# A hybrid decoder step on eight cores: constants between the first weight loads, one dependency per chunk of normed rows, the last norm on two engines, cache copies outside the mixer

## The chip, the cores and the metric

The kernel runs on the 8 cores of one Trainium2 chip. The cores share nothing but the memory system: each takes one of 8 prompts of 2048 tokens and 4 of 32 sample tokens through the whole layer, with the same weights. A core has five instruction queues that run side by side and meet only at semaphores: TensorE (PE; PEld is its weight load), VectorE (DVE), ScalarE (ACT), GpSimd (POOL) and SyncE (SP). SP and POOL also issue the DMAs. The metric is the device time of the slowest core in microseconds.

## What is computed

One layer over x of width 1024, for prompt and sample rows alike:

```
x += 0.5 * SwiGLU(RMSNorm(x))                 # FFN 1, inner width 2816
h  = RMSNorm(x);  z = h @ w_in
A  = dilated sliding-window attention, 3 groups x 4 heads x 128
B  = gated recurrence (HGRN2), 4 heads, state 128 x 128
C  = 4-head cross attention into 256 memory tokens (keys, values from RMSNorm(mem))
x += (sum of sigmoid(gate) * (branch @ w_branch)) @ w_out
x += 0.5 * SwiGLU(RMSNorm(x))                 # FFN 2
y  = RMSNorm(x)
```

Returned besides y are the prompt's keys and values, the states, and the key and value caches of the sample rows, shifted by one row. That shift is a plain copy of device memory to device memory: 44 MB in 168 pieces of at most 128 rows (256 KB). It touches no engine but SP, which issues it.

## The kernel before

The 2052 rows of a core lie transposed (channels on the 128 partitions, 8 chunks of 128 channels, rows along the free dimension) and are cut into five tiles, `ti` 0 to 4, of 416, 416, 416, 416 and 388 rows. Every matmul of a tile is 128x128 weights by 416 rows.

A small planner (`Prog`) keeps for each engine a list of instructions in program order and adds a semaphore wait where an instruction reads or writes what another engine or a DMA last touched, as told by `Dep` objects. A `Dep` stands for a whole thing: `dx[ti]` for all 8 chunks of x of a tile, `dh[ti]` for all 8 chunks of the normed h of a tile, `dact[si]` for the inner activations of a tile. `overlay(new, old)` makes the next user of `new` wait for all users of `old`, where both lie in the same memory. Each engine runs its list strictly in order, so a wait also holds up all that is queued behind it.

The stages, in order:

- **Start** (lines 1198 to 1223, `paced` L1205). `paced` issues the first loads alternately: x of tile 0 in two halves (SP), the gate and up weights of block `jj` 0 (POOL), then tile 1, block 1, tile 2, block 2, tiles 3 and 4. Each waits for the DMA two places before it in the list `flight`. As the first gate half is listed under the dependency that the up half then overwrites, a load that waits on either half waits on the up half. After all of these POOL runs `consts()` (L289): masks, an identity and the like, 18 small POOL instructions that use the memory of the inner activations as scratch, so `overlay(dact, [dt_])` makes the first writer of an activation (DVE, L424) wait for them.
- **FFN 1** (`ffn`, L441; `ffn_gu`, L412; `ffn_down`, L427). Two halves: tiles 0 to 2, then 3 and 4. In each, 11 blocks of 256 inner channels: gate and up matmuls (L419) into two PSUM banks for each of two 128-channel slices `j2`, Silu on ACT (L423), the product on DVE (L424). Then 8 output chunks (L432, L438). A ring of three weight buffers loads two blocks ahead. The norm of a tile: squares on ACT (L323), a ones-matmul (L326), Ln and Exp on ACT (L331, L332), then 8 chunks on DVE (`napply`, L338). The order of the first steps is tile 0 and 1 with block 0, tile 0 and 1 with block 1, tile 2 with blocks 0 and 1.
- **Mixer** (`mixer`, L1287). 12 attention units of 16 steps (`gt` 0 to 191); each step holds one attention tile, a part of the next unit's projection (L583) and one piece of a background chain: the recurrence, then `mem_all` (L906), whose rest is run out at the start of the last unit, then `att_sample` (L1059, the sample rows' attention; 12 loads `kvg`). In `mem_all`, `mem_tok` (L962) stores memory keys and values through a staging ring of two buffers (pmk, pmv), and `mem_sample` reads `kvm`, four loads in a ring of two. `issue_bulk` sends one cache copy every third step from SP.
- **Merge**, output projection, **FFN 2** as FFN 1, with the final norm: tiles 0 to 2 during the second half, tile 3 in the middle of the last output chunk (`mid2`), tile 4 after it (`after2`), three of its eight chunks on POOL (L336), all under one dependency `dx[4]`.

In `ffn`, one cache copy is issued for each step of the first half with `jj` of at least 1 (30 copies in each FFN); the merge issues 40, the mixer 64, and what is left goes at the end of FFN 2's first half.

Of the kernel before, what the change touches and what calls it, by code (L numbers as in the profile page):

```python
# [7 lines left out]
ALU = mybir.AluOpType  # L8
# [142 lines left out]
T = 2048  # L151
# [43 lines left out]
def build_nc():  # L195
# [41 lines left out]
    dh = [Dep(f"h{i}") for i in range(NG)]  # L237
# [51 lines left out]
    def consts():  # L289
# [22 lines left out]
        overlay(dact, [dt_])  # L312
# [28 lines left out]
    def to_h(ti, c):  # L341
        return hT[:, c, GT[ti]:GT[ti] + G[ti]], dh[ti]

    def to_x(ti, c):
        return xv(ti)[:, c, :], dx[ti]
# [66 lines left out]
    def ffn_gu(wb, j2, jj, si, ti, act, dact):  # L412
        n, t0 = G[ti], GT[ti]
        j = jj * 2 + j2
        pg = psF.next(); pu = psF.next()
        for p_, o, k in ((pg, 0, 0), (pu, 2048, 1)):
            wv = wb.t[:, o:o + 2048].rearrange("p (c n) -> p c n", c=8)
            for c in range(8):
                P.op(PE, lambda e, c=c, wv=wv, p_=p_: e.matmul(p_.t[:, :n], lhsT=wv[:, c, j2 * 128:(j2 + 1) * 128], rhs=hT[:, c, t0:t0 + n],  # L419
                                                             start=(c == 0), stop=(c == 7)),  # L420
                     reads=[wb.ds[k], dh[ti]], writes=[p_.d])
        sg = f32r.next()
        P.op(ACT, lambda e: e.activation(out=sg.t[:, :n], in_=pg.t[:, :n], func=AF.Silu), reads=[pg.d], writes=[sg.d])  # L423
        P.op(DVE, lambda e: e.tensor_tensor(out=act[:, j, si * 416:si * 416 + n], in0=pu.t[:, :n], in1=sg.t[:, :n], op=ALU.mult),  # L424
             reads=[pu.d, sg.d], writes=[dact[si]])
# [15 lines left out]
    def ffn(wgu, wd, steps, hooks, after, mid=lambda hf, ti, dp: None):  # L441
# [131 lines left out]
    def att_proj(s, g, si):  # L573
# [93 lines left out]
    def dh_of(t0, n):  # L667
        return [dh[i] for i in range(NG) if GT[i] < t0 + n and t0 < GT[i] + G[i]]
# [104 lines left out]
    def hg_sample_gates(h, wb, wq, wf):  # L773
        pb = psB.next()
        cluster(pb, NS, wq, T, [wb.d, dh[4]])
# [245 lines left out]
    def mem_sample(b):  # L1021
# [27 lines left out]
        if b + 2 < NS:  # L1049
            load_kvm(b + 2)  # L1050
# [431 lines left out]
```

How the kernel before makes its waits and increments, by code:

```python
                def body(e):  # L136
                    for rec in self.ops[eng_name]:
                        for s, k in rec["waits"]:
                            e.wait_ge(sems[s], semval[s][k])
                        inst = rec["fn"](e)
                        if rec["sig"]:
                            inst.then_inc(sems[rec["stream"]], 16 if rec["dma"] else 1)
```

## Time and profile before

| | us |
|---|---|
| median of 3 runs | 2071.93 |
| the three runs | 1987.12, 2071.93, 2167.87 |
| the profiled execution, its own time | 1987.51 |
| span of its slowest core (core 6) | 1985.9 |
| spans of the eight cores | 1975.3 to 1985.9 |

The profile is of the slowest core of that one execution. Times in it run from the core's first instruction. It has a page of totals and, for any stretch, several views: busy time of each engine in stretches with the granted clock of TensorE (1.00 is 2.4 GHz, 0.50 is 1.2 GHz), instructions in order of time, waits summed by who waited for whom, and the chain of work that ended last. "Landing" is the time from the issue of a DMA to its completion.

### The profile page before, as it was taken

To read this page: it belongs to the slowest core of one execution; us is meant where nothing else is said; L and a number is where in the kernel's file an instruction comes from. 1 tells how busy PE (TensorE), PEld (TensorE's weight loads), DVE (VectorE), ACT (ScalarE), POOL (GpSimd) and SP (SyncE) were. 2 spreads that over 40 slices of the span, in tenths; PEclk is the share of its full clock that TensorE was granted. 3 is DMA by queue.
4 is the path that set the end of the run, shared out by engine and by line. 5 is a ranking of instruction groups with operands and counts; after the bars stand their busy time and mean duration, and the time that the engine had idled before them with its cause. 6 is when DMAs were issued, how large, how long until landed. Compare 5 with 4: busy or idle time off the path is not lost.

```text
span 1985.9 us, 32963 instructions; the slowest of 8 cores (1975.3 to 1985.9 us)
## 1 busy us (share of the span) xinstructions
PE 1817.8 (92%) x11247; PEld 1034.9 (52%) x11247; DVE 778.5 (39%) x1629; ACT 675.3 (34%) x1433; POOL 104.1 (5%) x205
## 2 busy tenths in 40 slices
PE   2699999999998989888978869999999999999995
PEld 1355555555545555555545435555545555555553
DVE  1332211322255766667644444444464222113322
ACT  3233100332265666476344532222243111003321
POOL 1000000100000000000000100000000000001000
PEclk8799999999998999998799969999999999999998
DMA  6275434974552525334535656423314454345652
GB/s 163 89 131 103 97 69 76 201 125 76 119 107 66 116 51 113 75 70 117 116 79 127 124 93 170 102 63 87 70 68 95 107 108 116 70 79 124 130 115 90
DMA packets 48595, 203.32 MB, mean 102 GB/s; under 512 B 7600, under 2 KB 16432, under 8 KB 42288
## 3 DMA queue, kind: packets, MB, share of 16 engines
q0 software_dynamic: 25632, 108.01, 32.9%
q1 hardware_dynamic: 22800, 93.20, 14.5%
q8 instruction: 95, 1.56, 0.3%
q14 instruction: 68, 0.56, 0.1%
HBM read 278.93 MB, written 74.24 MB: 178 GB/s over the span
## 4 chain that ended last, share of the span: by engine, by line
PE 82%; DVE 5%; ACT 5%; issue 4%; DMA 3%; POOL 0%; ACTq 0%; DVEq 0%; SPq 0%; POOLq 0%
PE ps L419 31%; PE ps L432 15%; PE ps L583 11%; PE ps L1123 8%; PE ps L1126 4%; PE ps L664 2%; PE ps L326 2%; PE ps L724 1%; DMA R<-x_t 1%; PE ps L1189 1%; DVE hT L338 1%; DMA WB<-w1gu 1%; ACT bfr L323 1%; DMA R<-kvm 1%; DVE R L338 1%
## 5 line engine op out<-in xcount | busy, mean ns | idle before, releaser
L419 PE MATMUL ps<-hT,WB 128*128 128x416 bf16 (+1 forms) x3520 | 626.5, 339 | 40.5 <-DVE hT L338 40.5
L419 PEld LDWEIGHTS ps<-hT,WB 128*128 128x128 bf16 x3520 | 345.1, 98 | 312.9 <-issue 48.9
L424 DVE TENSOR_TENSOR R<-ps,f32r 128x416 bf16<-128x416 f32 (+1 forms) x220 | 128.8, 585 | 465.8 <-PE ps L419 331.6
L432 PE MATMUL ps<-R,WB 128*128 128x416 bf16 (+1 forms) x1760 | 310.4, 337 | 0.0
L423 ACT ACTIVATE f32r<-ps 128x416 f32<-128x416 f32 (+1 forms) x220 | 112.6, 512 | 580.5 <-PE ps L419 549.3
L583 PE MATMUL ps<-hT,WB 128*128 128x416 bf16 (+1 forms) x1320 | 264.1, 351 | 7.3 <-ACT R L644 6.5
L432 PEld LDWEIGHTS ps<-R,WB 128*128 128x128 bf16 x1760 | 172.1, 98 | 133.3
L1123 PE MATMUL ps<-hT,WB 128*128 128x416 bf16 (+1 forms) x960 | 189.1, 340 | 2.8 <-ACT R L1129 1.5
L583 PEld LDWEIGHTS ps<-hT,WB 128*128 128x128 bf16 x1320 | 128.1, 101 | 109.3 <-issue 24.4
L323 ACT ACTIVATE bfr<-R 128x416 bf16<-128x416 f32 (+4 forms) x185 | 98.0, 543 | 199.5 <-DVE R L438 113.1
L438 DVE SCALAR_TENSOR_TENSOR R<-ps,R 128x416 f32<-128x416 f32 x80 | 46.8, 585 | 255.7 <-PE ps L432 179.0
L1123 PEld LDWEIGHTS ps<-hT,WB 128*128 128x128 bf16 x960 | 94.2, 98 | 77.9 <-issue 6.4
L1126 PE MATMUL ps<-R,WB 128*128 128x416 bf16 (+1 forms) x480 | 103.9, 339 | 0.9 <-DVE R L655 0.9
L646 DVE TENSOR_TENSOR R<-ps,R 128x256 f32<-128x256 f32 x128 | 78.4, 612 | 39.1 <-PE ps L615 27.8
L338 DVE SCALAR_TENSOR_TENSOR hT<-R,vec,f32r 128x416 bf16<-128x416 f32 (+1 forms) x120 | 77.1, 643 | 41.4 <-ACT f32r L332 34.0
L326 PE MATMUL ps<-bfr,cbf 128*128 128x416 bf16 (+4 forms) x185 | 60.4, 348 | 35.5 <-ACT bfr L323 30.4
L621 ACT ACTIVATE R<-ps 128x128 bf16<-128x128 f32 (+1 forms) x192 | 66.1, 346 | 42.7 <-PE ps L615 17.0
L622 DVE TENSOR_TENSOR R<-R,cbf 128x128 bf16<-128x128 bf16 (+1 forms) x192 | 49.9, 260 | 61.9 <-ACT R L621 60.3
L1129 ACT ACTIVATE f32r<-ps 128x416 f32<-128x416 f32 (+1 forms) x68 | 34.8, 512 | 107.6 <-PE ps L1123 107.6
L1126 PEld LDWEIGHTS ps<-R,WB 128*128 128x128 bf16 x480 | 47.1, 98 | 38.6 <-issue 2.9
L1130 DVE TENSOR_TENSOR f32r<-ps,f32r 128x416 f32<-128x416 f32 (+1 forms) x68 | 39.8, 586 | 69.5 <-PE ps L1126 69.5
L547 ACT CAST R<-ps 128x416 bf16<-128x416 f32 (+1 forms) x96 | 48.1, 501 | 49.6 <-PE ps L583 28.2
(198 smaller groups left out, 1703.8 us busy)
## 6 DMA issues: line engine op xcount, KB each, us to landing
WB<-w1gu POOLq DMA_DIRECT2D x44, 512.0 KB, 8.8
WB<-w2gu POOLq DMA_DIRECT2D x44, 512.0 KB, 6.9
sw2v<-cw2v SPq DMA_DIRECT2D x60, 256.0 KB, 5.3
sw2k<-cw2k SPq DMA_DIRECT2D x60, 256.0 KB, 4.7
WB<-w1d POOLq DMA_DIRECT2D x16, 704.0 KB, 7.2
WB<-w2d POOLq DMA_DIRECT2D x16, 704.0 KB, 6.3
WB<-w_mrg POOLq DMA_DIRECT2D x8, 1152.0 KB, 10.8
WB<-w_att POOLq DMA_DIRECT2D x11, 768.0 KB, 10.8
```

The lines of the kernel that those rows point to most:

```text
L323: P.op(ACT, lambda e: e.activation(out=sb.t[:, :n], in_=src, func=AF.Square, scale=scale), reads=[d_src], writes=[sb.d])
L326: P.op(PE, lambda e: e.matmul(pb.t[:, :n], lhsT=ones_b, rhs=sb.t[:, :n], start=(c == 0), stop=(c == last)), reads=[sb.d, d_one], writes=[p ...
L338: P.op(eng, lambda e: e.scalar_tensor_tensor(out=dst, in0=src, scalar=gcol[:, c:c + 1], in1=rs.t[:, :n], op0=ALU.mult, op1=ALU.mult), read ...
L419: P.op(PE, lambda e, c=c, wv=wv, p_=p_: e.matmul(p_.t[:, :n], lhsT=wv[:, c, j2 * 128:(j2 + 1) * 128], rhs=hT[:, c, t0:t0 + n], start=(c == ...
L423: P.op(ACT, lambda e: e.activation(out=sg.t[:, :n], in_=pg.t[:, :n], func=AF.Silu), reads=[pg.d], writes=[sg.d])
L424: P.op(DVE, lambda e: e.tensor_tensor(out=act[:, j, si * 416:si * 416 + n], in0=pu.t[:, :n], in1=sg.t[:, :n], op=ALU.mult), reads=[pu.d, s ...
L432: P.op(PE, lambda e, j=j: e.matmul(pd.t[:, :n], lhsT=dv[:, j, :], rhs=act[:, j, si * 416:si * 416 + n], start=(j == 0), stop=(j == NJ - 1) ...
L583: P.op(PE, lambda e, c=c, pb=pb, kidx=kidx, n=n, t0=t0: e.matmul(pb.t[:, :n], lhsT=w3[:, kidx, c, :], rhs=hT[:, c, t0:t0 + n], start=(c == ...
L621: P.op(ACT, lambda e: e.activation(out=pt.t[:, 0:w], in_=sc.t[:, 0:w], func=AF.Exp, scale=SCALE), reads=[sc.d], writes=[pt.d])
L646: P.op(DVE, lambda e: e.tensor_tensor(out=av, in0=iv, in1=av, op=ALU.add), reads=[ob.d] + da, writes=da)
L1123: P.op(PE, lambda e, c=c, pg=pg, i=i: e.matmul(pg.t[:, :n], lhsT=gv[:, c, i, :], rhs=hT[:, c, t0:t0 + n], start=(c == 0), stop=(c == 7)), ...
L1126: P.op(PE, lambda e, c=c, pbr=pbr, bv=bv, br=br: e.matmul(pbr.t[:, :n], lhsT=bv[:, c, :], rhs=br[:, c, t0:t0 + n], start=(c == 0), stop=(c ...
```

## The change

1. `consts()` is called in the start loop right after the first weight block's two loads are issued, and no longer after all loads.
2. `paced` waits for the DMA three places before (the first three wait for none).
3. `dh[ti]` becomes eight dependencies, one for each chunk of normed rows; each matmul waits for its own chunk.
4. For the first block of tiles 0, 1 and 2 in FFN 1 (`fresh`), the four matmul groups (gate and up of both slices) run side by side: chunk 0 of all four, then chunk 1, and so on.
5. The final norm's output gets a dependency for each chunk (`dy`), tile 3's chunks are also split between DVE and POOL (three of eight on POOL), and tile 3's eight chunks are emitted behind the last residual addition instead of before it; its Ln and Exp stay where they were.
6. Cache copies: none in the mixer, two for each FFN step with `jj` of at least 2 (54 in each FFN), the rest (20) at the end of FFN 2's first half; the merge's 40 stay.
7. `kvm` gets a ring of four, all four loads are issued at once after the memory keys and values, behind the staging ring's last use. `kvg` loses two buffers: eight loads are issued at the start of the last unit, the last four as buffers come free; `att_sample` starts four steps later and does two samples a step.

```diff
-    dh = [Dep(f"h{i}") for i in range(NG)]
+    dh = [[Dep(f"h{i}_{c}") for c in range(8)] for i in range(NG)]
...
     def to_x(ti, c):
-        return xv(ti)[:, c, :], dx[ti]
+        dy[ti, c] = Dep()
+        overlay([dy[ti, c]], [dx[ti]])
+        return xv(ti)[:, c, :], dy[ti, c]
...
         nfin(pb, n, rs)
+        if POOL in engs:
+            yield
         for c in range(8):
...
-    def ffn_gu(wb, j2, jj, si, ti, act, dact):
+    def ffn_gu(wb, j2s, jj, si, ti, act, dact):
         n, t0 = G[ti], GT[ti]
...
+        todo = [(j2, o, k, psF.next()) for j2 in j2s for o, k in ((0, 0), (2048, 1))]
+        lead = todo if len(j2s) > 1 else ()
+
+        def mm(j2, o, k, p_, c):
             wv = wb.t[:, o:o + 2048].rearrange("p (c n) -> p c n", c=8)
+            P.op(PE, lambda e: e.matmul(p_.t[:, :n], lhsT=wv[:, c, j2 * 128:(j2 + 1) * 128], rhs=hT[:, c, t0:t0 + n],
+                                        start=(c == 0), stop=(c == 7)),
+                 reads=[wb.ds[k], dh[ti][c]], writes=[p_.d])
+        if lead:
             for c in range(8):
...
+                for t_ in todo:
+                    mm(*t_, c)
...
-                for j2 in range(2):
-                    hooks(hf, jj, ti, j2)
-                    ffn_gu(wbs[jj], j2, jj, groups.index(ti), ti, acts[hf], dacts[hf])
-                if hf == 0 and jj >= 1:
-                    issue_bulk(1, [dact0[0]])
+                for j2s in ((0, 1),) if (jj, ti) in fresh[hf] else ((0,), (1,)):
+                    hooks(hf, jj, ti, j2s[0])
+                    ffn_gu(wbs[jj], j2s, jj, groups.index(ti), ti, acts[hf], dacts[hf])
+                if hf == 0 and jj >= 2:
+                    issue_bulk(2, [dact0[0]])
...
-    kvm_r = Ring([Buf(r1a(60800 + i * 4096, 4096)) for i in range(2)])
-    kvg_m = [Buf(r1a(68992 + i * 2048, 2048)) for i in range(2)]
+    kvm_r = Ring([Buf(r1a(60800 + i * 4096, 4096)) for i in range(4)])
...
-        overlay([b.d for b in kvm_r.bufs], [d_memT])
+        overlay([b.d for b in kvm_r.bufs], [d_memT] + [b.d for b in mst_r.bufs])
...
-        load_kvm(0)
-        load_kvm(1)
+        for b in range(NS):
+            load_kvm(b)
...
         for i in range(12):
-            yield
+            if i % 2 == 0:
+                yield
             att_sample_one(i, kvg_b.pop(i), qs_b, pts, ob)
-            if i + 10 < 12:
-                load_kvg(i + 10)
+            if i + 8 < 12:
+                load_kvg(i + 8)
...
-        P.dma(q, fn, reads=[snap(flight[-2])] if len(flight) > 1 else [], writes=writes, **kw)
+        P.dma(q, fn, reads=[snap(flight[-3])] if len(flight) > 2 else [], writes=writes, **kw)
...
         pre_w.append(wb)
+        if i == 0:
+            consts()
     for ti in (3, 4):
         paced(SP, lambda e, ti=ti: e.dma_start(out=xv(ti).rearrange("p c n -> p (c n)"), in_=x_t[ti]), [dx[ti]])
-    consts()
...
-    ffn(w1gu, w1d, steps(first), hooks1, after1)
+    ffn(w1gu, w1d, steps(first), hooks1, after1, fresh=([(0, 0), (0, 1), (0, 2)], []))
...
-                    bg = att_sample()
+                    bg = chain(delay(4), att_sample())
...
-            if gt % 3 == 0:
-                issue_bulk(1, [asets[(u + 1) % 2]["dq"]])
-            if gt == 168:
-                for i in range(2):
-                    load_kvg(i)
...
         if (ti, dp) == (4, 7):
-            run(fsq[4].end(gfi, to_x, ydone, mix))
-
-    mix = (DVE, POOL, DVE, POOL, DVE, DVE, POOL, DVE)
+            for _ in fin3[0]:
+                pass
+            run(fsq[4].end(gfi, to_x, ydone, mix[4]))
+
+    mix = {3: (DVE, POOL, DVE, DVE, POOL, DVE, POOL, DVE), 4: (POOL, DVE, DVE, POOL, DVE, POOL, DVE, DVE)}
+    fin3 = []
 
     def mid2(hf, ti, dp):
         if hf == 1 and (ti, dp) == (4, 7):
-            return lambda: run(fsq[3].end(gfi, to_x, ydone))
+            def go():
+                fin3.append(fsq[3].end(gfi, to_x, ydone, mix[3]))
+                next(fin3[0])
+            return go
```

## Rows read from the trace of the kernel before

**Rows 1.** Page, busy time of an engine, share of the span, instructions
```profile
PE 1817.8 (92%) x11247; PEld 1034.9 (52%) x11247; DVE 778.5 (39%) x1629; ACT 675.3 (34%) x1433; POOL 104.1 (5%) x205
```
**Rows 2.** Stretches: us, busy PE PEld DVE ACT POOL (instructions), granted clock, DMA share, GB/s
```profile
300.00:400.00 100.00, 100.00 (x579) 56.33 (x578) 22.94 (x39) 17.78 (x32) 10.03 (x19) 1.00 0.73 142
1100.00:1200.00 100.00, 76.55 (x580) 44.45 (x578) 49.37 (x122) 47.34 (x115) 7.95 (x15) 0.85 0.65 122
```
**Rows 3.** Instructions in time order, first 105 us: start, busy us, what [idle before <-releaser]
```profile
21.12 8.37 PE L419 MATMUL ps<-hT,WB 128*128 128x416 bf16 x32 [7.54 <-DVE hT L338]
...
28.18 0.52 ACT L423 ACTIVATE f32r<-ps 128x416 f32<-128x416 f32 x1 [2.24 <-PE ps L419]
...
34.76 0.55 ACT L332 ACTIVATE f32r<-f32r 128x416 f32<-128x416 f32 x1
...
44.57 0.65 POOL L292 MEMSET cst<- 128x640 f32 x1
...
52.31 1.29 DVE L424 TENSOR_TENSOR R<-ps,f32r 128x416 bf16<-128x416 f32 x2 [31.33 <-POOL cbf L310]
...
53.51 5.93 DVE L338 SCALAR_TENSOR_TENSOR hT<-R,vec,f32r 128x416 bf16<-128x416 f32 x8
...
59.59 13.55 PE L419 MATMUL ps<-hT,WB 128*128 128x416 bf16 x64 [26.90 <-DVE hT L338]
...
87.67 17.56 PE L419 MATMUL ps<-hT,WB 128*128 128x416 bf16 x89 [6.05 <-DVE hT L338]
```
**Rows 4.** Chain that ended last, start: start, us, what
```profile
11.43 7.86 DMA WB<-w1gu
...
27.81 7.71 DMA WB<-w1gu
```
**Rows 5.** A stretch of 1 us in the start, columns as in group 2
```profile
19.00:20.00 1.00, 0.00 (x0) 0.00 (x0) 0.90 (x2) 0.00 (x0) 0.00 (x0) 1.00 0.00 0
```
**Rows 6.** Instructions in time order, ACT, then PE, at the memory keys' store
```profile
1058.87 0.58 ACT L968 COPY R<-ps 128x512 f32<-128x512 f32 x1 [8.60 <-DMA pmk<-R]
...
1059.87 2.59 PE L583 MATMUL ps<-hT,WB 128*128 128x416 bf16 x7 [6.54 <-ACT R L644]
```
**Rows 7.** DMAs of tile pmk (two stores)
```profile
DMA to landing us min/median/max: 2.3/6.8/11.3
```
**Rows 8.** Chain that ended last, end of the mixer
```profile
1110.29 12.20 DMA R<-kvm
```
**Rows 9.** Instructions in time order, PE, at the same place
```profile
1122.73 0.34 PE L1029 MATMUL ps<-R 128*128 128x1 bf16 x8 [2.31 <-DMA R<-kvm]
```
**Rows 10.** Instructions in time order, ACT, sample attention in the last unit
```profile
1168.44 0.17 ACT L1100 ACTIVATE R<-ps 128x4 bf16<-128x4 f32 x1
...
1169.70 0.18 ACT L1100 ACTIVATE R<-ps 128x4 bf16<-128x4 f32 x1
```
**Rows 11.** DMAs of tile kvg (12 loads)
```profile
DMA to landing us min/median/max: 4.6/8.9/22.2
```
**Rows 12.** Instructions in time order, the end
```profile
1962.01 1.80 PE L432 MATMUL ps<-R,WB 128*128 128x388 bf16 x10
...
1963.63 5.95 DVE L338 SCALAR_TENSOR_TENSOR R<-R,vec,f32r 128x416 f32<-128x416 f32 x8 [3.08 <-ACT f32r L332]
...
1972.70 0.62 DVE L338 SCALAR_TENSOR_TENSOR R<-R,vec,f32r 128x388 f32<-128x388 f32 x1 [2.65 <-ACT f32r L332]
...
1973.53 1.00 POOL L336 TENSOR_TENSOR R<-R,f32r 128x388 f32<-128x388 f32 x1 [32.29 <-DVE R L338]
...
1979.46 0.62 DVE L338 SCALAR_TENSOR_TENSOR R<-R,vec,f32r 128x388 f32<-128x388 f32 x1 [1.25 <-POOL R L336]
```
**Rows 13.** Page, DMA queue of SP: packets, MB, share of 16 engines' span
```profile
q1 hardware_dynamic: 22800, 93.20, 14.5%
```
**Rows 14.** Instructions in time order, POOL, FFN 2: a block's load
```profile
1617.92 0.53 POOL L408 DMA_DIRECT2D WB<-w2gu  x1 [15.83 <-PE ps L419]
```
**Rows 15.** DMA issues in 300 to 400: count, KB each, median us to landing
```profile
WB<-w1gu POOLq DMA_DIRECT2D x14, 512.0 KB, 12.6
```

More of the change, by code:

```diff
@@ L311, in consts @@
         P.op(POOL, lambda e: e.memset(vec[:, 57:64], 0.0), writes=[dc])
-        overlay(dact, [dt_])
+        overlay(dact0 + dact1, [dt_])
     def consts_lb():
@@ L410, in load_gu @@
         return wb
-    def ffn_gu(wb, j2, jj, si, ti, act, dact):
+    def ffn_gu(wb, j2s, jj, si, ti, act, dact):
         n, t0 = G[ti], GT[ti]
-        j = jj * 2 + j2
-        pg = psF.next(); pu = psF.next()
-        for p_, o, k in ((pg, 0, 0), (pu, 2048, 1)):
+        todo = [(j2, o, k, psF.next()) for j2 in j2s for o, k in ((0, 0), (2048, 1))]
+        lead = todo if len(j2s) > 1 else ()
+        def mm(j2, o, k, p_, c):
             wv = wb.t[:, o:o + 2048].rearrange("p (c n) -> p c n", c=8)
+            P.op(PE, lambda e: e.matmul(p_.t[:, :n], lhsT=wv[:, c, j2 * 128:(j2 + 1) * 128], rhs=hT[:, c, t0:t0 + n],
+                                        start=(c == 0), stop=(c == 7)),
+                 reads=[wb.ds[k], dh[ti][c]], writes=[p_.d])
+        if lead:
             for c in range(8):
[L419 to L425, printed above, removed]
+                for t_ in todo:
+                    mm(*t_, c)
+        for i, j2 in enumerate(j2s):
+            for t_ in () if lead else todo:
+                for c in range(8):
+                    mm(*t_, c)
+            pg, pu = todo[2 * i][3], todo[2 * i + 1][3]
+            j = jj * 2 + j2
+            sg = f32r.next()
+            P.op(ACT, lambda e, sg=sg, pg=pg: e.activation(out=sg.t[:, :n], in_=pg.t[:, :n], func=AF.Silu), reads=[pg.d], writes=[sg.d])
+            P.op(DVE, lambda e, sg=sg, pu=pu, j=j: e.tensor_tensor(out=act[:, j, si * 416:si * 416 + n], in0=pu.t[:, :n], in1=sg.t[:, :n], op=ALU.mult),
+                 reads=[pu.d, sg.d], writes=[dact[si]])
     def ffn_down(wb, dp, si, ti, act, dact, mid=None):
@@ L439, in ffn_down, with ffn @@
              reads=[pd.d, dx[ti]], writes=[dx[ti]])
-    def ffn(wgu, wd, steps, hooks, after, mid=lambda hf, ti, dp: None):
+    def ffn(wgu, wd, steps, hooks, after, mid=lambda hf, ti, dp: None, fresh=((), ())):
         for hf, groups in enumerate(HALF):
@@ L667, in dh_of @@
     def dh_of(t0, n):
-        return [dh[i] for i in range(NG) if GT[i] < t0 + n and t0 < GT[i] + G[i]]
+        return [d for i in range(NG) for d in dh[i] if GT[i] < t0 + n and t0 < GT[i] + G[i]]
     def delay(k):
@@ L1364, in after2 @@
         fsq[ti].chunk(dp)
-        if ti == 4 and mix[dp] == POOL:
-            xc = xv(4)[:, dp, :]
-            P.op(DVE, lambda e: e.tensor_scalar(out=xc, in0=xc, scalar1=gfi[:, dp:dp + 1], scalar2=None, op0=ALU.mult), reads=[dx[4], d_vec], writes=[dx[4]])
+        if ti in mix and mix[ti][dp] == POOL:
+            xc = xv(ti)[:, dp, :]
+            P.op(DVE, lambda e: e.tensor_scalar(out=xc, in0=xc, scalar1=gfi[:, dp:dp + 1], scalar2=None, op0=ALU.mult), reads=[dx[ti], d_vec], writes=[dx[ti]])
         if (ti, dp) == (4, 7):
-            run(fsq[4].end(gfi, to_x, ydone, mix))
-    mix = (DVE, POOL, DVE, POOL, DVE, DVE, POOL, DVE)
+            for _ in fin3[0]:
[3 more added lines that the diff above has]
+    fin3 = []
     def mid2(hf, ti, dp):
         if hf == 1 and (ti, dp) == (4, 7):
-            return lambda: run(fsq[3].end(gfi, to_x, ydone))
+            def go():
+                fin3.append(fsq[3].end(gfi, to_x, ydone, mix[3]))
+                next(fin3[0])
+            return go
     nf = norms_then([0, 1, 2], gfi, to_x, ydone)
```

27 lines of the change are left out of this document (13 added, 14 removed).

## The prediction

> **What bounds the kernel now.** I read the page's totals first, then the busy time by stretches, then, where PE was not busy, its waits and the instructions in order of time. PE is busy 92% of the span [rows 1]. In the FFNs and the merge it has no gap: from 300 to 400 it is busy 100.00 of 100 us at the full clock, while DMA is busy 0.73 of the time [rows 2]. There only less matmul work would help, and the change removes none. The time to win lies in the stretches where PE waits: the start, the mixer (from 1100 to 1200 only 76.55 us busy, at a granted clock of 0.85, that is, partly at 1.2 GHz [rows 2]) and the end.
>
> In the first 100 us PE waits 40.5 us in three places for the same thing, normed chunks from DVE: 7.54, 26.90 and 6.05 us [rows 3]. The long one is not a slow norm. Tile 1's scale is ready on ACT at 34.76 + 0.55 = 35.31. But DVE stands before two products (L424) queued ahead of the norm, and these wait 31.33 us for POOL: the constants, which POOL begins only at 44.57, behind the last paced load, have their scratch in the memory that the products write [rows 3]. So a job of under 8 us (44.57 to 52.31), started late, holds DVE, and DVE holds PE until 59.59.
>
> **The start.** Moved behind the first weight block, the constants run while the norm of tile 0 does, and end near 20, well before the first product near 27. Then tile 1's norm starts at 35.31, its chunks come every 5.93 / 8 = 0.74 us, and with a dependency for each chunk PE starts at 36.1 instead of 59.59: 23.5 gained. PE starts there at the lower clock in both kernels, and while it does, four matmuls a chunk take longer than 0.74, so DVE doesn't hold it back. Next late would be the weights of block 1, needed 8.37 after 36.1 [rows 3]; they were there at 27.81 + 7.71 = 35.5 in this trace [rows 4] and now start earlier.
>
> At tile 2 PE waited 6.05 for all eight chunks [rows 3]. Now it waits for one, 0.74: 5.3 gained. Behind that pause 89 matmuls took 17.56 us, against 0.173 each (100 us / 579 in 300 to 400 [rows 2]) or 15.4: the clock had fallen, and 2.2 comes back if the pause is gone. Four matmuls at full clock are 0.69 against a chunk every 0.74: 0.4 lost. The first wait, 7.54, gives little: the interleaved order needs the up weights at once, and they land at 11.43 + 7.86 = 19.3 [rows 4]; all four groups then end together, and the two Silus, one after the other, stand ahead of tile 1's squares on ACT as the Silu at 28.18 does now. I take 0. Sum of the start: -30.6.
>
> Three loads in flight instead of two should close holes: from 19 to 20 DMA moves nothing [rows 5], as the next x waits for the landing at 19.3. But the first x now shares the engines with a weight half, which can make tile 0's norm late by 2 or 3 us; the weights come earlier by about as much. Bounds: the four groups start at 19.3 and take 8.37 as now, ending at 27.7, and tile 1 comes near 38 (-28, and -25 if the clock stays low longer); or the norm comes 1 to 2 earlier (-33).
>
> **The mixer.** Two waits go. The fourth key and value piece waits 8.60 on ACT for a store (pmk) to leave its staging buffer, and PE loses 6.54 and then some at the lower clock [rows 6]. Of the two stores one took 2.3, this one 11.3 [rows 7]: in the code's order a cache copy stands just ahead of it on SP, and POOL issues the queries' weights, two `kvm` and two `kvg` loads at the same time. After the change only the weights are left beside it. If it lands in 2.3, all 8.60 goes; if it shares with the weight load, about 5 or 6 us remain, and 3 is gained. Nearer to its sibling: -7.0 (bounds -3 and -9).
>
> The `kvm` wait shows how the chain misleads: it has 12.20 us of DMA there [rows 8], but that is the flight of the load; PE worked through most of it and waited 2.31 [rows 9]. So -2.3 (0 to -3), not -12. The four loads now wait on POOL for the last store, but the first is read only ten steps on, and behind them POOL's list holds nothing until the last unit.
>
> In the last unit `att_sample` did one sample a step, each 1.26 us behind the last (1168.44 to 1169.70 [rows 10]), 15.1 in all. Two in a step save only the second one's share of the tile, and come later; the steps before run without them. I count 13 for the pairs and 2 or 3 more for the plain steps: +1.0. The last four `kvg` loads are issued as the first samples finish, four steps, about 8.6 us, ahead of their use, against a median landing of 8.9 [rows 11]: bounds -4 and +7.
>
> The copies themselves cost the mixer nothing I can find: neither ACT, DVE nor PE waits there for a DMA but in the two places above. Taking them out is worth 0 in itself (bounds +2 and -8, the second if they slow what the trace doesn't name). Where they go: each FFN block of three tiles takes 15.83 + 1.07 = 16.9 us [rows 14], and gets six copies instead of three. By SP's queue a MB costs 14.5% of 1985.9 / 93.20 = 3.1 us of all engines [rows 13], so six are 4.9 us (estimate) instead of 2.4. What hides it: a block's load is issued two blocks, 33.7 us, ahead of use. Where DMA was fullest, in 300 to 400, it landed after 12.6 and PE stayed 100% busy [rows 2, 15]. I take 0.
>
> **The end.** PE's last matmuls end at 1963.8, but the last residual addition stands on DVE behind tile 3's eight chunks (1963.63 + 5.95) and starts at 1969.5. After it tile 4's norm begins at 1972.70 and, as all chunks write one dependency, DVE and POOL take turns: the last ends at 1980.1, and the span 5.8 later [rows 12]. Now the addition goes first, at 1963.9, and the scale of tile 4 is ready 5.6 earlier, at 1967.1. If DVE and POOL run side by side, DVE's ten chunks end near 1972; but then 3.3 MB of y leave from 1965.4 on, 10.2 us at 3.1 a MB, so they drain near 1975.6 and only 5.8 is gained. If the two engines exclude each other, ten chunks of 0.62 to 0.66 and six of 1.00 with their gaps take 13.8 from 1963.6: end at 1977.4, 2.7 gained. No row has both at work. I take the middle, -4.3.
> The Trainium skill has a rule that speaks against this part ("SBUF — State Buffer", section "SBUF: two separate sides"): VectorE with two SBUF inputs and GpSimd reading SBUF share one read port, held for a whole instruction, the other blocked. Both instructions here are of that kind. By it the end gives 2.7, and the sum would be 1946 instead of 1944.
>
> **Sum.** -30.6 - 7.0 - 2.3 + 1.0 - 4.3 = -43.2: the span 1985.9 becomes 1942.7, and the profiled execution's 1987.5 becomes 1944.3. That execution agrees with the lowest of the three times shown; their median, 2071.9, is 84 above it, and no row of this profile explains that. The forecast is for an execution like the profiled one; its ratio is 0.978.
>
> **Rivals.**
> - *A new wait in the last unit.* The four late `kvg` loads land behind the merge's first weights, which now are queued ahead of them on POOL. One landing of 22.2 was seen [rows 11]; less 8.6 of cover that is 13.6, and the time 1958. Against it: those weights wait only for the memory queries to end, before the first sample.
> - *A slower first norm.* The first x lands 3 later, the four groups wait for the up weights, tile 1's norm slips: with the clock low longer, the start gives 22 to 25 instead of 30.6, 1950 to 1953.
> - *The copies mattered more.* Without them the mixer's pauses, and the spells at 1.2 GHz behind them, shrink; 8 to 15 more, 1929 to 1936. Against it: the pauses I followed hang on ACT and DVE work.
> - *Engines that exclude each other at the end*: by the 13.8 above, 1946. About 0.5, as no row has them together; it stays inside the forecast's range. The Trainium skill's page named above is why it is listed.
> - *The other side: weights late in the FFNs.* Doubled copies delay the loads. It decides where a load takes over 33.7 us; to end over 2% slower each of the 18 blocks must lose (40 + 43) / 18 = 4.6 us, so land after 38, three times the 12.6 of the fullest stretch: 2027 and more.
> - *The change moves the wait only*: DVE freed at 27, but tile 1's data or scale later than shown. As the scale was ready at 35.31 in this very trace, I give this nothing apart.
>
> **Chances.** Forecast (1934 to 1955, holding the exclusion or not) 0.61; new wait 0.13; slower norm 0.11; copies mattered 0.11; weights late 0.04. The range 1930 to 1960 leaves out the far half of the copies' case, the weights and little of the new wait. Two per cent, about what a measurement of this kernel can tell from no change, lies at 1947.8, just above the forecast. Faster by over 2%: seven tenths of the forecast's 0.61 (0.43), the copies' 0.11, a fifth of the new wait's and slower norm's 0.24 (0.05), together 0.59; slower 0.04; within, 0.37.
>
> **What would show it.** Right: the constants end near 20, PE's second block of matmuls starts near 36, no pause at tile 2; ACT's wait for pmk under 3; no wait for `kvm`; the last residual addition right behind the last matmul. Wrong: PE waiting for w1gu or w2gu; `kvg` as a releaser in the last unit; PE starting tile 1 after 40; POOL and DVE taking turns at the end would cost 1.6 of it.

## The result and the profile after

The changed kernel takes 1953.14 us (median of 4 executions, 1952.38 to 2227.22); the kernel before, run beside it, 2029.52 (1985.88 to 2167.87). Some executions of either kernel were disturbed on one die, as were cores 4 to 7 in the profile of the second experiment: the ratios leave such executions out, and that profile is read on cores 0 to 3. The ratio after to before is **0.9834, interval 0.981 to 0.9858**: 1.7% faster, and a gain of two per cent lies just outside the interval. The forecast was 1944, with a gain of over 2% the likelier; the time lies in the range of 1930 to 1960, some 5 us short of that gain.

The profiled execution took 1953.68; its slowest core is 7, no longer 6. The spans of the cores, with their granted clocks:

```profile
core 1: 1941.0 us, clock 0.972
...
core 6: 1943.1 us, clock 0.971
core 7: 1952.1 us, clock 0.967
```

For every stage I take the first and the last start of one line's matmuls on each core, as the view of one line gives them. On core 7 of the changed kernel (columns: count, ns min/median/max, first and last start, forms):

```profile
L599 PE MATMUL ps<-hT,WB x1320: 324/339/554, 550.9 to 1077.5; 128*128 128x416 bf16 x150, 128*128 128x388 bf16 x39
L599 PE MATMUL ps<-hT,R x120: 325/339/339, 505.5 to 533.4; 128*128 128x416 bf16 x96, 128*128 128x388 bf16 x24
...
L1203 PE MATMUL ps<-R,WB x320: 325/339/339, 1400.2 to 1466.9; 128*128 128x416 bf16 x128, 128*128 128x388 bf16 x32
```

So core 7's start lasts 505.5, its mixer 1077.5 - 505.5 = 572.0, its output projection 66.7. Means over the eight cores, in us (the names in front are those of the experiments below):

| kernel | start, to the first projection | mixer, to the last projection | to the last merge gate | output projection | from there to the end | span, mean |
|---|---|---|---|---|---|---|
| before | 531.9 | 570.6 | 320.3 | 69.6 | 487.6 | 1980.9 |
| **after** | **504.5** | **568.2** | **320.2** | **66.7** | **485.5** | **1945.8** |
| e_consts | 516.5 | 570.7 | 321.3 | 69.7 | 487.6 | 1966.4 |
| before, cores 0 to 3 | 531.2 | 569.9 | 320.4 | 69.6 | 487.6 | 1979.5 |
| e_chunk, cores 0 to 3 | 526.8 | 569.2 | 319.6 | 66.6 | 487.2 | 1970.2 |
| e_nofresh | 510.4 | 566.3 | 319.9 | 66.7 | 485.5 | 1949.7 |
| e_start | 506.5 | 568.6 | 320.1 | 66.7 | 486.0 | 1948.7 |
| e_wmq | 504.2 | 568.9 | 320.1 | 66.7 | 485.6 | 1946.3 |
| e_wmq2 | 504.7 | 569.5 | 320.7 | 66.7 | 485.6 | 1948.0 |
| e_mst | 505.1 | 560.1 | 320.2 | 66.8 | 485.8 | 1938.8 |
| e_bulk | 504.1 | 567.1 | 320.2 | 66.6 | 485.3 | 1944.2 |
| e_dy | 504.8 | 568.1 | 320.5 | 66.7 | 480.4 | 1941.2 |
| e_dve | 504.2 | 568.3 | 320.1 | 66.7 | 478.6 | 1938.7 |
| e_best | 505.1 | 560.3 | 320.2 | 66.8 | 478.8 | 1932.0 |
| e_all | 507.7 | 561.1 | 320.1 | 66.8 | 478.9 | 1935.5 |

Against before: -27.4, -2.4, -0.1, -3.0, -2.1, together -35.0. Within a kernel the mixer's column varies by up to 6.5 on either side of its mean, but the means of the kernels with the same mixer (after, e_nofresh, e_start, e_wmq, e_dy, e_dve) lie between 566.3 and 568.9; the mixer's -2.4 is hardly more than that scatter. The start varies by 2 to 6 from core to core, the output projection by 0.1, the stretch from there to the end by 2.3 or less.

**The start**, core 7, in time order (start, busy us, what, idle before):

```profile
9.76 0.65 POOL L292 MEMSET cst<- 128x640 f32 x1
...
15.18 1.87 ACT L323 ACTIVATE bfr<-R 128x416 bf16<-128x416 f32 x4 [4.46 <-DMA R<-x_t]
...
17.52 0.10 POOL L311 MEMSET vec<- 128x7 f32 x1
...
19.15 4.59 DVE L338 SCALAR_TENSOR_TENSOR hT<-R,vec,f32r 128x416 bf16<-128x416 f32 x8 [14.07 <-ACT f32r L332]
19.95 8.38 PE L425 MATMUL ps<-hT,WB 128*128 128x416 bf16 x32 [2.25 <-DVE hT L338]
...
36.98 4.59 DVE L338 SCALAR_TENSOR_TENSOR hT<-R,vec,f32r 128x416 bf16<-128x416 f32 x8 [5.83 <-ACT f32r L332]
37.78 13.63 PE L425 MATMUL ps<-hT,WB 128*128 128x416 bf16 x64 [3.52 <-DVE hT L338]
...
60.66 19.68 PE L425 MATMUL ps<-hT,WB 128*128 128x416 bf16 x111 [0.77 <-DVE hT L338]
```

The constants end at 17.6, tile 1 starts at 37.78 instead of 59.59 [rows 3], tile 2 waits 0.77 instead of 6.05. One row was not forecast: eight normed chunks take 4.59, not 5.93.

**The mixer**, core 7, at the memory keys' store (first SP's queue, then POOL, ACT and PE, each in time order):

```profile
1017.16 3.07 SPq L986 DMA_DIRECT2D pmk<-R  x2
1021.99 8.40 SPq L986 DMA_DIRECT2D pmv<-R  x2
...
1019.38 0.53 POOL L932 DMA_DIRECT2D WB<-w_mq  x1 [49.91 <-PE ps L653]
...
1029.40 0.59 ACT L983 COPY R<-ps 128x512 f32<-128x512 f32 x1 [7.03 <-DMA pmk<-R]
...
1030.41 2.93 PE L599 MATMUL ps<-hT,WB 128*128 128x416 bf16 x8 [4.97 <-ACT R L660]
```

The wait for pmk that was to go is still there: 7.03 where it was 8.60 [rows 6]; over the cores 5.9 to 8.1, mean 6.9, where it was 6.3 to 9.5, mean 7.7. The wait for `kvm` [rows 9] is gone; before, three of the eight cores had it (1.8, 2.3 and 3.0), the others none.

**The end**, core 7, DVE and then POOL in time order:

```profile
1932.61 0.56 DVE L454 SCALAR_TENSOR_TENSOR R<-ps,R 128x388 f32<-128x388 f32 x1 [3.44 <-PE ps L448]
1933.08 0.64 DVE L338 SCALAR_TENSOR_TENSOR R<-R,vec,f32r 128x416 f32<-128x416 f32 x1
1935.12 1.41 DVE L338 SCALAR_TENSOR_TENSOR R<-R,vec,f32r 128x416 f32<-128x416 f32 x2 [1.39 <-POOL R L336]
1937.89 0.65 DVE L338 SCALAR_TENSOR_TENSOR R<-R,vec,f32r 128x416 f32<-128x416 f32 x1 [1.37 <-POOL R L336]
...
1933.94 1.06 POOL L336 TENSOR_TENSOR R<-R,f32r 128x416 f32<-128x416 f32 x1 [24.14 <-ACT bfr L323]
1936.73 1.06 POOL L336 TENSOR_TENSOR R<-R,f32r 128x416 f32<-128x416 f32 x1 [1.73 <-DVE R L338]
1938.75 2.02 POOL L336 TENSOR_TENSOR R<-R,f32r 128x416 f32<-128x416 f32 x2 [0.96 <-DVE R L338]
```

The last addition stands where it was wanted, right ahead of the norm, but the two engines still take turns, one chunk at a time; the last of the 16 ends at 1947.1, 14.0 after the first began.

### The profile page after: what moved, and what is told of

The parts are those of the page before. It is cut to its first block, busy times and chain, and to the rows that moved or that the text cites. A ratio compares the mean times of both kernels' runs of the same rounds, so it can differ in the third digit from the quotient of the medians.

```text
span 1952.1 us, 32897 instructions; the slowest of 8 cores (1941.0 to 1952.1 us)
## 1 busy us (share of the span) xinstructions
PE 1815.7 (93%) x11247; PEld 1033.4 (53%) x11247; DVE 773.2 (40%) x1629; ACT 676.1 (35%) x1433; POOL 107.2 (5%) x208
## 4 chain that ended last, share of the span: by engine, by line
PE 84%; ACT 5%; DVE 5%; issue 3%; DMA 2%; POOL 0%; ACTq 0%; DVEq 0%; POOLq 0%; SPq 0%
PE ps L425 31%; PE ps L448 16%; PE ps L599 11%; PE ps L1137 8%; PE ps L1140 4%; PE ps L680 2%; PE ps L326 2%; PE ps L740 2%; PE ps L1203 1%; ACT bfr L323 1%; DMA R<-x_t 1%; PE ps L1001 1%; PE ps L631 1%; ACT R L637 0%; DMA pmk<-R 0%
## 5 line engine op out<-in xcount | busy, mean ns | idle before, releaser
L338 DVE SCALAR_TENSOR_TENSOR hT<-R,vec,f32r 128x416 bf16<-128x416 f32 (+1 forms) x120 | 70.8, 641 | 44.0 <-ACT f32r L332 44.0
```

Of the source, the lines that this page charges most:

```text
L338: P.op(eng, lambda e: e.scalar_tensor_tensor(out=dst, in0=src, scalar=gcol[:, c:c + 1], in1=rs.t[:, :n], op0=ALU.mult, op1=ALU.mult), read ...
```

## The experiments

Each has the change as its ground, but the first two, which have the kernel before. Ratios are to the kernel before, run beside them.

**e_consts, the constants alone**

```diff
         pre_w.append(wb)
+        if i == 0:
+            consts()
```

> The kernel before with one edit: the constants are built right behind the first weight block's loads. If the constants' late start alone held tile 1, its eight chunks run on DVE from 35.31 and PE starts tile 1 near 41.5 instead of 59.59: the time from the start to the first projection matmul falls by about 18 on every core, the pause of 6 at tile 2 stays, and the whole falls by about 18 (ratio 0.991). Rival, the constants now hold the issue of the second weight block on POOL by their 8 us, and PE waits there instead: the stretch falls by 10 or less. Out projection stays at 69.6 in either.

Ratio 0.9922 (0.9904 to 0.994). The start is 15.4 shorter on the mean of the cores (13.4 to 18.2 by core), where 18 was expected: core 6, whose rows gave the 18, was one of the latest before. PE on core 0:

```profile
40.67 13.64 PE L419 MATMUL ps<-hT,WB 128*128 128x416 bf16 x64 [8.81 <-DVE hT L338]
...
68.84 6.36 PE L419 MATMUL ps<-hT,WB 128*128 128x416 bf16 x25 [6.05 <-DVE hT L338]
```

Tile 1 starts at 40.67, where 41.5 was expected, and tile 2 keeps its 6.05. So the constants' late issue was what held tile 1, and it is over half of the 27.4 that the start gives.

**e_chunk, the dependencies by chunk alone**

```diff
-    dh = [Dep(f"h{i}") for i in range(NG)]
+    dh = [[Dep(f"h{i}_{c}") for c in range(8)] for i in range(NG)]
...
-    reads=[wb.ds[k], dh[ti]]
+    reads=[wb.ds[k], dh[ti][c]]
```

> The kernel before with one edit: a dependency for each chunk of normed rows. The constants stay late, so tile 1 still starts only after 52.3, but each of the three waits of the start ends at the first chunk instead of the eighth: about 5 each, together 12 to 16 off the stretch up to the first projection matmul. Theory A, the one dependency also made each DVE chunk wait for the chunk before it: the chunks fall from 0.74 to 0.57 each, and the out projection, whose last tile waits for a norm, falls from 69.6 to 66.7, the 3.0 that the changed kernel showed there. Theory B, those 3.0 came from copies moved out of the mixer or another part: the out projection stays at 69.6 and the chunks at 0.74.

Ratio 0.9942 (0.9924 to 0.996). The start gives only 4.4 of the 12 to 16. PE on core 0 shows why:

```profile
54.49 15.86 PE L419 MATMUL ps<-hT,WB 128*128 128x416 bf16 x64 [23.78 <-DVE hT L338]
...
79.59 0.34 PE L419 MATMUL ps<-hT,WB 128*128 128x416 bf16 x1 [0.77 <-DVE hT L338]
80.16 0.34 PE L419 MATMUL ps<-hT,WB 128*128 128x416 bf16 x1 [0.23 <-DVE hT L338]
```

PE starts earlier, but its first group then runs at the pace of the chunks, one matmul every 0.57, of which 0.23 is waiting: the wait is cut into pieces. What the first tile wins is lost as well, since tile 1 stands behind the constants either way (23.78). The 64 matmuls of tile 1 take 15.86 instead of the 13.55 of [rows 3]. On the other question theory A holds. In the output projection DVE takes two chunks between two additions; with the constants alone, then with the dependencies alone (core 0 of each):

```profile
1478.82 1.40 DVE L338 SCALAR_TENSOR_TENSOR hT<-R,vec,f32r 128x416 bf16<-128x416 f32 x2
```

```profile
1475.89 1.20 DVE L338 SCALAR_TENSOR_TENSOR hT<-R,vec,f32r 128x416 bf16<-128x416 f32 x2
```

and the projection takes 66.6, not 69.6. Under one dependency each chunk is a writer of the same thing as the chunk before, and the planner makes it wait for DVE's own semaphore. In [rows 3] eight chunks of 0.65 each stood one behind the other in 5.93; without that wait they overlap and take 4.59. No view listed it as a wait.

**e_nofresh, the first blocks group by group**

```diff
-    ffn(w1gu, w1d, steps(first), hooks1, after1, fresh=([(0, 0), (0, 1), (0, 2)], []))
+    ffn(w1gu, w1d, steps(first), hooks1, after1)
```

> The changed kernel with one edit: the first block of tiles 0 to 2 runs one matmul group after the other again, with the dependencies by chunk kept. If the four groups side by side only fill the chunk's rhythm of 0.57, the first group of tile 1 takes 8 x 0.57 = 4.6 instead of 8 x 0.36 = 2.9, and that of tile 2 4.6 instead of 1.4: 4 to 5 longer up to the first projection matmul, somewhat more if the clock falls in the gaps. If the order gives nothing, as the groups end together and ACT and DVE then have all their work at once, it stays within 1 of 504.5.

The start is 510.4, 5.9 longer: the first theory, a little above its 4 to 5. PE on core 1:

```profile
37.53 16.27 PE L425 MATMUL ps<-hT,WB 128*128 128x416 bf16 x64 [3.52 <-DVE hT L338]
...
63.04 0.34 PE L425 MATMUL ps<-hT,WB 128*128 128x416 bf16 x1 [0.77 <-DVE hT L338]
63.60 0.34 PE L425 MATMUL ps<-hT,WB 128*128 128x416 bf16 x1 [0.23 <-DVE hT L338]
```

The broken rhythm of e_chunk is back (16.27 against 13.63). The dependencies by chunk pay fully only with four groups side by side to fill the time between chunks. With 15.4, 4.4 and 5.9 the parts make 25.7 of 27.4; 1.7 is left for the third load in flight, which was not run alone, and for what the parts do to one another, as they were taken from two different kernels.

**e_start, the first x without weights beside it**

```diff
-        P.dma(q, fn, reads=[snap(flight[-3])] if len(flight) > 2 else [], writes=writes, **kw)
+        k = len(flight)
+        P.dma(q, fn, reads=[snap(flight[0 if k == 2 else k - 3])] if k > 1 else [], writes=writes, **kw)
```

> The changed kernel with one edit: the first gate half waits for the first half of x (it waited for nothing), so that both halves of the first x load without weights beside them. If the sharing is what made tile 0's norm late, the second half of x lands near 11 again instead of 15.1, tile 0's norm starts near 15 instead of 19, and PE's first block ends when the up weights are there; the start gives 2 to 4 (504.5 to 500.5 to 502.5). If the weights come later by as much as x comes earlier, it stays within 1 of 504.5.

Ratio 0.9825 (0.9806 to 0.9845), the start 2.0 longer than after's: neither of the two, as the weights come later by more than x comes earlier. PE on core 4 now stops for the up weights:

```profile
17.48 0.51 PE L425 MATMUL ps<-hT,WB 128*128 128x416 bf16 x1 [3.57 <-DVE hT L338]
23.12 7.88 PE L425 MATMUL ps<-hT,WB 128*128 128x416 bf16 x31 [5.14 <-DMA WB<-w1gu]
```

Tile 0's block needs all of x and both weight halves; the order only decides which is late.

**e_wmq, the queries' weights two steps later**

```diff
+        yield from delay(2)
         P.dma(POOL, lambda e: e.dma_start(out=wHI.t, in_=w_mq), writes=[wHI.d])
         for b in range(NS):
             load_kvm(b)
-        yield from delay(3)
+        yield from delay(1)
```

> The changed kernel with one edit: the load of the memory queries' weights, and the four loads of the sample's memory behind it, are issued two steps later, so that the store (pmk) that ACT waits for leaves its staging buffer without them beside it. Theory A, the store shares the DMA engines with that weight load: its landing falls from about 8 to about 2 or 3, ACT's wait for it from 5.9 to 8.1 to under 3, and the mixer gets 4 to 8 shorter, unless the later weights make a wait of their own. Theory B, the store is slow whatever runs beside it: landing and wait stay, the mixer is within 1.5 of the changed kernel's mean of 568.2.

Ratio 0.9808 (0.9776 to 0.9841). Nothing moved: the mixer is 568.9, ACT's wait for pmk 6.4 to 8.7 by core. The edit didn't do what it says. POOL on core 4:

```profile
1017.37 0.53 POOL L933 DMA_DIRECT2D WB<-w_mq  x1 [49.86 <-PE ps L653]
```

The load had long stood at the head of POOL's queue and waits for PE's last read of the buffer that it fills, the key weights; later in the list is not later in time. So this run tells nothing of the two theories, and the next one does.

**e_wmq2, the queries' weights behind the stores**

```diff
+        overlay([wHI.d], [wHI.d] + [b.d for b in mst_r.bufs])
         P.dma(POOL, lambda e: e.dma_start(out=wHI.t, in_=w_mq), writes=[wHI.d])
```

> The changed kernel with one edit: the load of the memory queries' weights waits until the last memory value has left the staging ring, so nothing of it runs beside the stores. Theory A, the store that ACT waits for shares the DMA engines with this load: its landing falls from 8.3 to 2 to 4 and ACT's wait for it from 5.9 to 8.1 to under 3; PE then waits for the late weights instead, so the time itself need not fall. Theory B, the store is slow for another reason (the ring of two alone, SP's own stores beside it): landing and wait stay as they are.

Ratio 0.9816 (0.9792 to 0.9839). Theory A. The load is issued at 1022.73, behind the stores, and on core 4 the four stores land in at most 2.7; on no core does ACT wait for pmk. But PE then waits for the weights, 6.3 to 11.1 by core, and the mixer stays at 569.5 (POOL, PE, then the landing of the two pmv stores and the two pmk stores):

```profile
1022.73 0.53 POOL L933 DMA_DIRECT2D WB<-w_mq  x1 [57.18 <-DMA pmv<-R]
...
1034.84 2.75 PE L1002 MATMUL ps<-hT,WB 128*128 128x388 bf16 x8 [10.06 <-DMA WB<-w_mq]
...
DMA to landing us min/median/max: 2.0/2.0/2.7
```

**e_mst, four staging buffers**

```diff
-    mst_r = Ring([Buf(r1a(73088 + i * 2048, 2048, F32)) for i in range(2)])
+    mst_r = Ring([Buf(r1a(68992 + i * 2048, 2048, F32)) for i in range(4)])
```

> The changed kernel with one edit: four staging buffers for the memory keys and values instead of two, so that no piece waits for a store. If that wait (5.9 to 8.1 by core) lies on PE's path with all its length, the mixer falls by 6 to 8 on every core, ratio to the changed kernel 0.9965. If the pause is covered by work that PE or ACT would wait for anyway, or the next wait (the loads of the sample's memory, POOL's queue) takes its place, it falls by under 2.

Ratio 0.9779 (0.9763 to 0.9794). The mixer falls to 560.1, by 8.1 on the mean of the cores. The stores are as slow as ever beside the weights, but neither ACT nor PE waits for them; PE on core 2 waits 2.13 for the queries' weights (PE, then the landing of the four stores):

```profile
1027.34 1.47 PE L1001 MATMUL ps<-hT,WB 128*128 128x388 bf16 x8 [2.13 <-DMA WB<-w_mq]
...
DMA to landing us min/median/max: 2.2/9.5/11.5
```

So the term that the forecast put at -7.0 was a real one, and the change simply did not collect it.

**e_bulk, the cache copies back in the mixer**

```diff
-                if hf == 0 and jj >= 2:
-                    issue_bulk(2, [dact0[0]])
+                if hf == 0 and jj >= 1:
+                    issue_bulk(1, [dact0[0]])
...
+            if gt % 3 == 0:
+                issue_bulk(1, [asets[(u + 1) % 2]["dq"]])
```

> The changed kernel with one edit: the cache copies are issued where they were before (one every third step of the mixer, one for each step of the first halves of the FFNs). The forecast's theory, that the copies cost the mixer nothing but at the wait for pmk: the mixer stays within 2 of 568.2, ACT's wait for pmk grows to between 6.3 and 9.5 as before the change, FFNs and merge stay as they are. Rival, the copies slow the mixer in places the trace doesn't name: 4 or more longer on the mean of the cores. The start and the out projection stay at 504.5 and 66.7 either way; if the out projection goes back to 69.6, the copies and not the dependencies had made it shorter.

Ratio 0.9819 (0.9792 to 0.9846); mixer 567.1, 1.1 under after's. The forecast's 0 stands, the rival of copies that mattered falls, and the out projection stays at 66.6, so the copies had no part in its 3.0. ACT's wait for pmk is 6.3 to 9.2, mean 7.6, where after has 6.9, e_dy 7.3 and e_wmq 7.4: what the copy beside the store costs, 0.2 to 0.7, is within the scatter of the cores.

**e_dy, the last chunks independent of one another**

```diff
-        dy[ti, c] = Dep()
-        overlay([dy[ti, c]], [dx[ti]])
+        if c == 0:
+            dy0[ti] = Dep()
+            overlay([dy0[ti]], [dx[ti]])
+        dy[ti, c] = Dep()
+        overlay([dy[ti, c]], [dy0[ti]])
```

> The changed kernel with one edit: the chunks of the last norm wait for all readers of x once, not each for the chunk before it. Theory A, the turns of DVE and POOL at the end come from the program's dependencies: the stretch from the last residual addition to the last chunk falls from 14.0 to about 8, chunks of both engines overlap at 0.6 and 1.0, and the end is 3 to 6 earlier. Theory B, the engines exclude each other: chunks that overlap get longer, the sum of their durations stays at 12 or more, and the end is at most 2 earlier.

Ratio 0.9789 (0.9772 to 0.9807), the end 5.1 earlier. Core 6, DVE and POOL in time order, then the chunks of either that run beside the other's (count, ns min/median/max, first and last start, forms):

```profile
1930.32 9.40 DVE L338 SCALAR_TENSOR_TENSOR R<-R,vec,f32r 128x416 f32<-128x416 f32 x10
...
1929.45 7.72 POOL L336 TENSOR_TENSOR R<-R,f32r 128x416 f32<-128x416 f32 x6 [22.41 <-ACT f32r L332]
```

```profile
L338 DVE SCALAR_TENSOR_TENSOR R<-R,vec,f32r x5: 1355/1384/1447, 1930.9 to 1936.2; 128x416 f32<-128x416 f32 x4, 128x388 f32<-128x388 f32 x1
L336 POOL TENSOR_TENSOR R<-R,f32r x5: 1344/1347/1410, 1930.5 to 1935.8; 128x388 f32<-128x388 f32 x3, 128x416 f32<-128x416 f32 x2
```

So the turns came from the program, theory A: each chunk's `overlay` took in the reads of x by the chunk before, which had been given to another engine. Without them all 16 take 10.3 instead of 14.0. But the engines are not free of each other either. Side by side a chunk takes 1.34 to 1.41 on POOL, where it took 1.00 to 1.06 in the changed kernel, and 1.36 to 1.45 on DVE instead of 0.62 to 0.65. The changed kernel itself has one such meeting, between the last chunk of tile 3 and the first of tile 4 that POOL has (core 7):

```profile
1939.77 1.00 POOL L336 TENSOR_TENSOR R<-R,f32r 128x388 f32<-128x388 f32 x1
1939.91 1.30 DVE L338 SCALAR_TENSOR_TENSOR R<-R,vec,f32r 128x416 f32<-128x416 f32 x1 [1.37 <-POOL R L336]
```

There POOL, which starts first, is not slowed, and DVE ends 0.44 after it. The Trainium skill ("SBUF — State Buffer", section "SBUF: two separate sides") says that of two such instructions the one that starts first has the shared port for the whole instruction, and the other blocks. In e_dy one chunk of each engine takes (1936.2 - 1930.9) / 4 = 1.3 together; whole chunks one behind the other would take 0.64 + 1.06 = 1.7, and at the pace that each engine keeps alone, 0.55 and 1.01 a chunk (e_dve below; two in 2.02 above), 1.6. The trace agrees that the one holds the other up for most of a chunk, and not that it does so for the whole of it. What they share in the rest no run here tells, and POOL's spans are rough in this profile.

**e_dve, all last chunks on DVE**

```diff
-    mix = {3: (DVE, POOL, DVE, DVE, POOL, DVE, POOL, DVE), 4: (POOL, DVE, DVE, POOL, DVE, POOL, DVE, DVE)}
+    mix = {3: [DVE] * 8, 4: [DVE] * 8}
```

with the edit of e_dy and, so that the last norm still comes in two steps, `if isinstance(engs, list):` for `if POOL in engs:`. With POOL's chunks go six small products by the norm's gain, which DVE did for them behind earlier additions.

> The changed kernel with two edits: the chunks of the last norm wait for all readers of x once, as in the run with that edit alone, and all sixteen chunks of the last two tiles run on DVE. Theory A, two engines side by side at a price: with both, 16 chunks took 10.3; on DVE alone 16 x 0.63 = 10.1, so the end comes out equal within 0.5 (out projection to end near 480.4), and the second engine brings nothing. Theory B, GpSimd still carries something: the end is 1 to 3 later. Against the changed kernel's 485.5 both give about 5 less, ratio to before near 0.979.

Ratio 0.9776 (0.9749 to 0.9804); the end is at 478.6, neither equal nor later but 1.8 earlier than with both engines. Core 1:

```profile
1931.19 8.85 DVE L338 SCALAR_TENSOR_TENSOR R<-R,vec,f32r 128x416 f32<-128x416 f32 x16
```

One engine does in 8.85 (0.55 a chunk, each starting before the last has ended) what two did in 10.3. Counted from the last addition, as POOL began before it, the chunks end 9.3 behind it instead of 9.9; the rest of the 1.8 lies behind the last chunk, from which the span still has 3.1 to 3.3 by core instead of 4.0 to 4.5. The second engine costs.

**e_best and e_all, what helped together**

e_best has the edits of e_dve and e_mst; e_all has that of e_start too.

> The changed kernel with two of the edits tried alone: all chunks of the last norm on DVE, with the independent dependencies, and four staging buffers for the memory keys and values. If both gains hold side by side: mixer 560, out projection to end 478.6, together 15 less than the changed kernel, about 1938 beside its 1953, ratio to before near 0.975. If the slowest core's clock takes some of it back, 1941 to 1945.

> The run before (all last chunks on DVE, four staging buffers) with the first gate half held back as in the other start edit. The three add up if they are independent: mixer 560, end 478.6, and the start as that edit alone shows it, 500.5 to 504.5. It tells whether a gain in the first 40 us reaches the end or is lost to the clock further on.

e_best: 1938.97, **ratio 0.9748 (0.9731 to 0.9765)**. Mixer 560.3 and end 478.8 are those of the single edits: they add up, and this version is faster than both kernels (0.9748 / 0.9834 = 0.991 of the changed one). e_all: 1941.59, 0.9757 (0.9738 to 0.9777), its start 2.6 longer, as in e_start.

## Why the prediction was right and wrong

The sum was -43.2 for the slowest core's span. Measured: -35.1 on the mean of the cores, and 1985.9 - 1952.1 = 33.8 on the slowest.

- **Start, -30.6 forecast, -27.4 measured on the mean.** The mechanism was right in each step: the constants end by 18, tile 1 starts at 37.78 for 36.1 on core 7 (36.9 on the mean), tile 2's pause is 0.77. On core 6, from whose rows the sum was made, the start fell by 30.1 (534.3 to 504.2). Most of the missing 3.2 is that one core was taken for all: its start was the longest before, 2.4 above the mean. The rest, 0.8, is what tile 1 is late on the mean, and it belongs to what was taken as 0, the first norm and block. x's second half does come late, behind the first weights (squares wait 4.46 for it), but the first block still ends earlier, at 28.33 (core 7) instead of 29.49 (core 6 before). Only with that end, as the four groups end together, come ACT's load of a function table (1.28) and both Silus, and tile 1's squares behind them; before, the load was over by then (ACT, core 7 after, then core 6 before):

```profile
27.89 1.28 ACT L439 ACT_TABLE_LOAD   x1 [8.84 <-PE ps L425]
...
29.99 3.62 ACT L323 ACTIVATE bfr<-R 128x416 bf16<-128x416 f32 x8
```

```profile
24.14 1.28 ACT L423 ACT_TABLE_LOAD   x1 [9.20 <-PE ps L419]
...
28.60 3.61 ACT L323 ACTIVATE bfr<-R 128x416 bf16<-128x416 f32 x8
```

  The forecast had counted the two Silus and not the load. Its own bound for a smaller gain, tile 1 near 38, is what core 7 shows, so of the rival "slower first norm" only the late x came true, not its 22 to 25. The claim that "DVE doesn't hold it back" needs the four groups; e_nofresh puts a price of 5.9 on them, which the forecast had not told apart.
- **The store pmk, -7.0 forecast, -0.8 measured (mean wait 7.7 to 6.9; 7.3 and 7.4 in e_dy and e_wmq).** This is the step that failed, and the largest part of what is missing. The choice was between a store that lands in 2.3 and one that shares with the weight load, so that 5 or 6 remain; I took the first as nearer to its sibling [rows 7]. But the sibling leaves before the load is issued, and the load is let go by the end of the key matmuls, the very thing that the second store follows. They meet whatever else is moved: e_wmq shows that the place in the list doesn't part them, e_wmq2 that the load is the cause, e_mst what the wait was worth (8.1). Of what stood beside the store the change took away all but the one that mattered.
- **kvm, -2.3, and the last unit, +1.0.** The wait is gone, and no new one came: PE waits for `kvg` at most 0.9 on any core, so that rival falls. But only three of the eight cores had the wait for `kvm`, core 6 among them; on the mean of the cores it was 0.9. Mixer -2.4 and the stretch to the last merge gate -0.1 leave room for both terms, within the scatter; neither was tried alone, so what each gave is not shown.
- **The end, -4.3 forecast, -2.1 measured.** The failed step is "if DVE and POOL run side by side": the text asked whether the engines exclude each other, and not whether the program lets them run together. Per-chunk dependencies for the output did not free the chunks, as the waits ran over x, the input. The 2.7 for engines that exclude each other came near by accident; e_dy shows that turns by dependency cost 5.1, so that the end side by side would have given 7.2, and that the engines' hindrance is a matter of its own. The better case of the forecast, 5.8, doesn't follow from its figures either: a drain at 1975.6 is 10.3 before the old end, and it names nothing for the rest.
- **Copies, 0.** Right, in the mixer (e_bulk) and in the FFNs, which are as long with the copies back (e_bulk: start 504.1, end 485.3) and where PE has no gap in this stretch, at a DMA share of 0.83, so "weights late" falls (core 7; us, busy PE PEld DVE ACT POOL, granted clock, DMA share, GB/s):

```profile
1580.00:1680.00 100.00, 100.00 (x571) 55.62 (x570) 19.53 (x33) 13.46 (x26) 4.75 (x9) 1.00 0.83 153
```

- **Not forecast: -3.0 in the output projection.** The same edit, dependencies by chunk, also took a wait of DVE on itself out of the norms that write h; the row was in view [rows 3] (5.93 for 8), but nothing there says that a chunk could start before the last had ended.
- **The slowest core.** The rows ahead of the forecast are core 6's. That core fell by 42.8, almost the sum, but in part by luck: its start fell as forecast, but its mixer's 6.0 lies within its own scatter (565.1 to 572.4 in the runs with the same mixer), and 2.9 come from the output projection, which was not in the sum. Core 7, slowest after, has 572.0 in the mixer where core 6 had 572.1 before. So the slowest core's time fell like the mean's, and the missing 8 are, by stages, 3.2 of the start, 6.9 of the mixer, 2.2 of the end, less 1.1 and 3.0 that came better: 8.2.

The gain of over two per cent was missed with them: with pmk collected, as in e_mst, the ratio is 0.9779 (0.9763 to 0.9794).

## What to carry to other kernels

Ask what lets a transfer go before asking what is beside it: a load that is released by the same instruction as a slow store will meet it wherever it stands in the list. Here two more buffers were worth 8.1, and a queue without the copies nothing that shows. When a dependency is split, follow both sides of it, the reads of the input too, and count what the coarse one cost in waits of an engine on itself. See on how many cores a wait stands before it goes into a sum. Before giving work to a second engine, time the first alone on all of it.

## What the runs showed of the hardware

- Two elementwise streams over SBUF on DVE and POOL hold each other up for most of a chunk (e_dy: a chunk on DVE 1.38 instead of 0.64, on POOL 1.35 instead of 1.06; one of each in 1.3, where one behind the other takes 1.6). In e_consts, where the constants meet the first norm, two of POOL's small masks take 0.68 and 0.62 instead of 0.29, while DVE's eight chunks take 5.99 instead of 5.93.
- A store of 256 KB that lands in 2.0 alone takes 9.4 beside a load of 1 MB and the next store (core 7 of the changed kernel, at 1019 to 1030).
- The mixer's length scatters by up to 11 between cores that run the same list, with the granted clock. In the changed kernel cores 4 (mixer 563.1) and 2 (572.3) differ in such spells, first core 4, then core 2 (us, busy PE PEld DVE ACT POOL, granted clock, DMA share, GB/s):

```profile
580.00:600.00 20.00, 15.58 (x157) 11.02 (x156) 12.49 (x40) 14.65 (x37) 0.53 (x1) 0.91 0.30 63
```

```profile
580.00:600.00 20.00, 16.43 (x149) 11.39 (x148) 12.34 (x40) 14.44 (x36) 0.53 (x1) 0.77 0.34 63
```

  Core 2 is busy longer and has done less, at 0.77 against 0.91 of the full clock, that is, for more of the time at 1.2 GHz. Why the one falls lower than the other behind like pauses stays open; it was read, not tried.
